# The front of a hybrid encoder kernel rebuilt: x read in columns, first scores in row halves, the router and the first gather moved

## The chip, the core and the metric

The kernel runs on one core of one Trainium2 chip. Its five engines run unsynchronized and meet at semaphores: TensorE (PE) for products and transposes, VectorE (DVE), ScalarE (ACT), GpSimd (POOL), and SyncE (SP), whose queue issues nearly all transfers. The metric is device microseconds of one launch. Everything is float32.

## The reference

One encoder layer for 256 tokens of width 1024, then top-4-of-32 experts:

```python
h = rmsnorm(x, norm1_g)
z = h @ w_in                      # q, k, v of mixer A; latents of mixer B; two gates
o_a = dilated_mixture(qa, ka, va) # 8 heads of 64, softmax with a distance bias
o_b = mla(latents ...)            # 8 heads, low-rank q / kv, rotary part of 32
merged = sigmoid(ga) * (o_a @ w_a_out) + sigmoid(gb) * (o_b @ w_b_out)
x = x + merged @ w_o
h2 = rmsnorm(x, norm2_g)
logits = h2 @ w_router + b_router # top 4 of 32, softmax over the four
x = x + sum(gate * expert(h2))    # w_gate_up 1024x2048, clamped SwiGLU, w_down 1024x1024
out = rmsnorm(x, final_g)
```

## The kernel before, in words

The weights stream through a ring in SBUF of 24 slots of 1 MB (128 partitions x 2048 words). The front (all that comes before the experts) needs 27 slot loads, `FRONT`: latent 2, qk 4, v 2, uq, uk, uv, gates 8, out 4, wo 4; they use slots 0 to 15 in turn (`LATE = 16`), while slots 16 to 23 hold activations. Each of the 32 experts takes 12 slots (8 up, 4 down), so the ring holds two experts, and there are 32 x 12 = 384 expert slot loads. TensorE counts each slot it has finished with in `freed`; SP's queue is in order and waits for that count ahead of each load that reuses a slot (L350 for the front, L362 for single expert slots, L393 for groups of four). The SP program says which expert slots of the first turn come when: 11 to 15, 0, 1, then 16, 17 after mixer A's and B's scores, 2, 18, 19, 3 to 6, 20, then 7 to 10 as the wo slots come free, 21, 22 after the last router product (`part_done`), 23 after the sum banks have been opened (`opened`). After that the second turn's loads wait for the experts' own products.

The front in TensorE's order. x comes in rows; ACT and DVE square it, POOL takes the power -0.5, DVE scales x to `xs`, and PE transposes `xs` 16 times (L1039) into `hT` (h in columns: 8 tiles k of 128 x 256), on whose way out of PSUM `norm1_g` is multiplied in. Then the latent product (16 products of 416 columns, L1051), q and k (64 of 256 columns, L1061), v (16 of 512 columns, L1116) with the first two heads' scores in between. A float32 product is two MATMUL instructions, so the views count twice as many. Mixer A then runs pair by pair of heads, p = 0 to 3: for each head PE transposes the probabilities (`turn_probs`, L1089) and makes the scores of the head two further on (`scores`, L1080: per head two products over all 128 rows, of a q with the other head's 64 rows zeroed, `qmT`), then a piece of mixer B's projections (L1130, L1134) and the product with v (`attend`, L1101). DVE adds the bias and takes the maximum (`maxes`, L764), then normalizes (`norms`, L778), and takes the output (L783); ACT makes the exponentials; POOL builds each head's bias. Then mixer B's scores and the gates, both output projections, and the merge.

The end of the front: `merged @ w_o` in 32 products of 512 columns (`project`, L1249): first both halves of token tile t = 0, then t = 1, n = 0, then t = 1, n = 1. Between them `turn_rows` transposes the new x of t = 0 (L1225) and `route` makes the router's product with the router weights stationary and four row groups of the result side by side, which `add_parts` folds into rows. For t = 1 this comes after the last `project`. Then `choose` (top 4 of the logits), a product that counts the tokens per expert, `pick` (which token goes to which place), and `gather_first` (32 MATMUL, L1300), which puts the tokens of the first two experts into columns. `open_sums` (L1244) puts the residual into the four banks (0 to 3) in which the experts' outputs add up, by a product with the identity.

## Time and profile before

| what | value |
|---|---|
| time, median of 3 runs | 1134.76 us (1134.4 to 1135.06) |
| time of the profiled execution | 1134.09 us |
| its span | 1132.3 us |
| PE busy / DVE / ACT / POOL | 1091.9 / 223.8 / 125.4 / 30.3 us |
| moved by DMA | 434.61 MB, 384 GB/s over the span |
| chain that ended last | PE 65%, DMA 32% |

The span is the profiled execution from its first to its last record; 1.8 us of its time lie around it. PE's busy time is modelled and counts matmuls that overlap, so it says where PE has work and not that it is at its peak.

### The profile page before, as it was taken

What the parts mean: (1) busy time and instruction counts of PE and PEld (TensorE: products, weight loads), DVE (VectorE), ACT (ScalarE), POOL (GpSimd) and SP (SyncE); (2) the same over time, 40 slices, a digit from 0 to 9 for tenths busy, and PEclk for the clock granted to TensorE, in tenths of its full rate; (3) what the DMA queues carried; (4) which work ended last, traced back from release to release, by engine and by line L of the source; (5) the groups of instructions that cost most, each with busy time, mean ns of one, the idle gap of its engine ahead of it and who ended that gap; (6) DMA issues with size and microseconds to landing.
All of it is one profiled execution on the core that took longest, in us unless ns stands there. A gap on an engine that the chain in (4) does not pass through costs nothing.

```text
span 1132.3 us, 12526 instructions
## 1 busy us (share of the span) xinstructions
PE 1091.9 (96%) x5278; PEld 482.5 (43%) x5279; DVE 223.8 (20%) x549; ACT 125.4 (11%) x271; POOL 30.3 (3%) x43
## 2 busy tenths in 40 slices
PE   7999999999999999999999999999999999999996
PEld 5858887443333333333333333333333333333332
DVE  1264213331111111111111121111111111111112
ACT  1053111210000000000000010000000000000001
POOL 1250000000000000000000000000000000000000
PEclk9999999999999999999999999999999999999999
DMA  9934366399999999999999999999999999999995
GB/s 362 411 144 168 130 222 233 144 396 421 432 432 432 429 431 433 431 432 433 432 431 431 435 428 429 439 428 429 438 428 431 435 429 431 434 429 431 417 421 232
DMA packets 31484, 434.61 MB, mean 384 GB/s; under 512 B 6944, under 2 KB 7200, under 8 KB 9440
## 3 DMA queue, kind: packets, MB, share of 16 engines
q1 hardware_dynamic: 26960, 430.33, 90.1%
q10 hardware_dynamic: 4496, 3.87, 1.1%
q8 instruction: 22, 0.36, 0.1%
q14 instruction: 6, 0.05, 0.0%
HBM read 433.14 MB, written 1.05 MB: 383 GB/s over the span
## 4 chain that ended last, share of the span: by engine, by line
PE 65%; DMA 32%; DVE 1%; ACT 1%; issue 0%; POOL 0%; DVEq 0%; SPq 0%; POOLq 0%
DMA ring<-in_up 32%; PE ps L1352 26%; PE ps L1366 11%; PE ps L1172 5%; PE ps L1300 3%; PE ps L1374 3%; PE ps L1186 2%; PE ps L1249 2%; PE ps L1061 2%; PE ps L1361 2%; PE ps L1116 1%; PE ps L1080 1%; PE ps L1051 1%; PE ps L1336 1%; PE ps L1330 1%; PE ps L1089 1%
## 5 line engine op out<-in xcount | busy, mean ns | idle before, releaser
L1352 PE MATMUL ps<-ring,work 128*64 128x512 f32 x2048 | 470.7, 605 | 20.2 <-DMA ring<-in_up 20.2
L1352 PEld LDWEIGHTS ps<-ring,work 128*64 128x64 f32 x2048 | 141.8, 138 | 317.8 <-issue 283.8
L1366 PE MATMUL ps<-ring,work 128*64 128x512 f32 x1024 | 226.8, 595 | 1.6 <-DVE work L977 1.6
L918 DVE TENSOR_SCALAR work<-ps 128x512 f32<-128x512 f32 x32 | 22.1, 691 | 698.1 <-PE ps L1352 698.1
L1366 PEld LDWEIGHTS ps<-ring,work 128*64 128x64 f32 x1024 | 70.6, 137 | 133.7 <-issue 128.0
L1300 PEld LDWEIGHTS ps<-work 128*128 128x128 f32 x512 | 61.8, 191 | 24.0 <-issue 22.7
L1300 PE MATMUL ps<-work 128*128 128x128 f32 x512 | 70.3, 281 | 0.5 <-DVE work L904 0.5
L1374 PE MATMUL ps<-work 64*128 64x512 f32 x264 | 65.6, 615 | 0.7 <-ACT work L658 0.7
L1172 PE MATMUL ps<-work,ring 128*128 128x256 f32 x256 | 56.6, 379 | 0.0
L631 ACT ACTIVATE work<-ps 128x256 f32<-128x256 f32 x33 | 12.7, 383 | 355.5 <-PE ps L1336 355.5
L1172 PEld LDWEIGHTS ps<-work,ring 128*128 128x128 f32 x256 | 48.5, 190 | 6.6
L658 ACT ACTIVATE work<-ps 128x512 f32<-128x512 f32 x32 | 19.1, 597 | 212.0 <-PE ps L1366 212.0
L1374 PEld LDWEIGHTS ps<-work 64*128 64x128 f32 x264 | 22.7, 186 | 43.1 <-issue 41.5
L653 ACT ACTIVATE work<-work 128x512 f32<-128x512 f32 x32 | 20.2, 630 | 163.6 <-DVE work L915 163.6
L1361 PE MATMUL ps<-work 32*64 32x512 f32 x256 | 34.8, 613 | 0.0
L635 ACT ACTIVATE work<-ps 128x512 f32<-128x512 f32 x31 | 18.5, 597 | 93.5 <-PE ps L1300 93.5
L1249 PE MATMUL ps<-ring 128*128 128x512 f32 x64 | 28.5, 595 | 0.0
L1186 PE MATMUL ps<-ring 128*128 128x256 f32 x128 | 28.1, 380 | 0.0
L500 POOL TENSOR_TENSOR sums<-sums,eps 128x1 f32<-128x1 f32 x4 | 2.2, 552 | 956.9 <-DVE sums L847 956.9
L1061 PE MATMUL ps<-work,ring 128*128 128x256 f32 x128 | 27.8, 379 | 0.0
L977 DVE COPY work<-ps 128x512 f32<-128x512 f32 x32 | 22.1, 691 | 26.6 <-PE ps L1330 26.6
L1061 PEld LDWEIGHTS ps<-work,ring 128*128 128x128 f32 x128 | 24.3, 190 | 3.6 <-issue 0.3
(157 smaller groups left out, 520.9 us busy)
## 6 DMA issues: line engine op xcount, KB each, us to landing
ring<-in_up SPq DMA_DIRECT2D x52, 4096.0 KB, 45.2
ring<-in_down SPq DMA_DIRECT2D x26, 4096.0 KB, 44.1
ring<-in_up SPq DMA_DIRECT2D x48, 1024.0 KB, 10.8
ring<-in_down SPq DMA_DIRECT2D x24, 1024.0 KB, 10.6
ring<-in_front SPq DMA_DIRECT2D x22, 1024.0 KB, 17.2
ring<-in_front SPq DMA_DIRECT2D x2, 832.0 KB, 7.5
ring<-in_x SPq DMA_DIRECT2D x2, 512.0 KB, 4.2
ring<-in_x ACTq DMA_DIRECT2D x1, 1024.0 KB, 4.8
```

The source lines that it names most:

```text
L653: act.activation(sig, gate_c, ACT.Sigmoid, scale=ALPHA).then_inc(sig_ready, 1)
L918: return dve.tensor_scalar(up_c, ps[:, UP, :], LIMIT, -LIMIT, ALU.min, ALU.max)
L977: dve.tensor_copy(actT, ps[:, MIX, :]).then_inc(actT_ready, 1)
L1061: last = pe.matmul(ps[:, c // 2, c % 2 * SEQ:(c % 2 + 1) * SEQ], w[:, k % 2, c * P:(c + 1) * P], hT[:, k, :], start=k == 0 and c % 2 == 0, ...
L1172: last = pe.matmul(ps[:, 6 + g % 2, c * SEQ:(c + 1) * SEQ], w[:, k, c * P:(c + 1) * P], hT[:, k, :], start=k == 0, stop=k == KT - 1)
L1186: last = pe.matmul(ps[:, d % 4, m * SEQ:(m + 1) * SEQ], w[:, c, d % 4 * P:(d % 4 + 1) * P], oT[:, 4 * m + c, :], start=c == 0, stop=c == 3)
L1249: return pe.matmul(ps[:, 4 + 2 * t + n, :], gateT[:, k, t * P:(t + 1) * P], w[:, k % 2, n * BANK:(n + 1) * BANK], start=k == 0, stop=k == ...
L1300: return pe.matmul(ps[:, bank, q * 2 * CAP:(q + 1) * 2 * CAP], h2[:, t, k * P:(k + 1) * P], pick[:, t, :], start=first, stop=last, skip_gr ...
L1352: last = pe.matmul(ps[n * CAP:(n + 1) * CAP, bank, :], x, w[bank - GATE][:, n * BANK:(n + 1) * BANK], start=k == 0, stop=k == KT - 1, skip ...
L1361: pe.matmul(ps[n * CAP:(n + 1) * CAP, bank, :], expert_row[rows, b, :], up_bias[rows, :], start=False, stop=False, skip_group_check=True)
L1366: last = pe.matmul(ps[n * CAP:(n + 1) * CAP, Y, :], lhs(actT, k), w[:, n * BANK:(n + 1) * BANK], start=k == 0, stop=k == KT - 1, skip_grou ...
L1374: return pe.matmul(ps[:, n, :], gatedT[rows, b, t, :], y_e[rows, :], start=False, stop=False, skip_group_check=True)
```

## The change

It makes several edits in the front and leaves the experts' products as they are.

1. **x in columns.** The host gives x a second time, transposed, with four norm weights packed ahead of it (`x_cols`, 1.07 MB, read in three parts straight into `hT`). DVE multiplies `norm1_g` in. The latent product runs on columns that are not yet normalized; the row of 1/rms comes from a product of ones with a diagonal matrix (bank 6) ahead of k = 7, and DVE multiplies it into `hT` for all that follows. The latents are scaled by row later. The 16 transposes and the small column loads of norm weights go.
2. **Warm-up.** Nine products of ones with ones ahead of everything.
3. **Queues.** SP issues the x parts, latent slot 0 in two halves, the rows of x and the tables; ACT issues none of them.
4. **Scores of mixer A in row halves.** q is kept for a pair of heads, and the two heads' products use rows 0 to 63 and 64 to 127, into banks 0 and 1; `scores_a` makes both heads of a pair at once.
5. **Sums.** They lie in banks 4 to 7, where the w_o product was; ACT copies the residual in.
6. **Router and gather.** The router's product has the rows of x stationary, in order of k, and gives logits directly; for t = 1 half of it, and half of the first gather of t = 0, lie between the last `project` products; the picks are built per token tile.

```diff
+        squared = view("a", 0, TT, D)
+        diag = view("a", 3072, TT, P)
+        all_ones = view("a", 3328, P)
+        qT = view("a", 0, HEADS // 2, SEQ)
...
+        GATE, UP, Y, MIX, SUM = 0, 1, 2, 3, 4
...
+            def x_part(n):
+                a, z = ((0, COLS + 2 * SEQ), (COLS + 2 * SEQ, COLS + 4 * SEQ), (COLS + 4 * SEQ, COLS + 8 * SEQ))[n]
+                sp.dma_start(work[:, a:z], x_cols[:, a:z]).then_inc(s_xT[n], 16)
+            x_part(0)
+            dst, src = front[0]
+            sp.dma_start(dst[:, 0:2 * LATENT], src[:, 0:2 * LATENT]).then_inc(s_half, 16)
+            x_part(1)
+            sp.dma_start(dst[:, 2 * LATENT:], src[:, 2 * LATENT:]).then_inc(loaded[0], 16)
+            x_part(2)
             for t in range(TT):
                 sp.dma_start(xrow[:, t:t + 1, :], x_rows[:, t:t + 1, :]).then_inc(s_x[t], 16)
...
+            sp.dma_start(const[:, :], table[:, 0:fixed_width]).then_inc(s_ident, 16)
             for n, (dst, src) in enumerate(front):
+                if n == 0:
+                    continue
                 if n >= LATE:
                     sp.wait_ge(freed, n - LATE + 1)
                 sp.dma_start(dst, src).then_inc(loaded[n % LATE], 16)
+                if n == FIRST["qk"]:
+                    sp.dma_start(tables, table[:, fixed_width:front_width]).then_inc(s_const, 16)
+                if n == FIRST["qk"] + 3:
+                    sp.dma_start(bias_tables, table[:, front_width:table_width]).then_inc(s_tab, 16)
+                if n == FIRST["gates"] + 2:
+                    sp.dma_start(router_w, w_router[0].rearrange("(k p) e -> p k e", p=P)).then_inc(s_mid, 16)
+                    sp.dma_start(router_b, b_router[0:1, :].to_broadcast([P, E])).then_inc(s_mid, 16)
...
-            sp.wait_ge(part_done, TT)
+            sp.wait_ge(logit_done, TT)
             expert_load(0, 22)
             sp.wait_ge(opened, 1)
+            sp.wait_ge(h2_ready, 2 * TT)
             expert_load(0, 23)
...
+            pool.memset(all_ones, 1.0).then_inc(ones_set, 1)
...
-            pool.wait_ge(hT_ps, 4)
-            pool.memset(qmT, 0.0).then_inc(cleared, 1)
...
+            def open_sums(t, n):
+                return act.activation(ps[:, SUM + 2 * t + n, :], xrow[:, t, n * BANK:(n + 1) * BANK], ACT.Copy)
+            x2_square(0, 0)
+            x2_square(0, 1)
+            act.wait_ge(x2T_ps, 2)
+            act.activation(x2T[:, 4:8, 0:P], ps[:, 1, :].rearrange("p (a b) -> p a b", a=4), ACT.Copy).then_inc(x2T_a, 1)
+            open_sums(0, 0)
+            open_sums(0, 1)
+            x2_square(1, 0)
+            open_sums(1, 0)
+            x2_square(1, 1)
+            open_sums(1, 1).then_inc(opened, 1)
...
+            for k in range(KT):
+                if k in (0, 2, 4):
+                    dve.wait_ge(s_xT[k // 2], 16)
+                dve.tensor_scalar(hT[:, k, :], hT[:, k, :], g1[:, k:k + 1], None, ALU.mult).then_inc(hT_ready, 1)
+            dve.wait_ge(s_ident, 16)
...
+                dve.tensor_scalar(diag[:, t, :], ident, sums[:, 2 + t:3 + t], None, ALU.mult).then_inc(diag_ready, 1)
+            dve.wait_ge(row_ready, 1)
+            for j in range(4):
+                dve.wait_ge(*((hT_read, 1), (freed, 1), (hT_read, 2), (freed, 2))[j])
+                dve.tensor_tensor(hT[:, 2 * j:2 * j + 2, :], hT[:, 2 * j:2 * j + 2, :], ps[:, 6, 0:SEQ].unsqueeze(1).to_broadcast([P, 2, SEQ]),
+                                  ALU.mult).then_inc(hT_normed, 1)
...
+                last = dve.tensor_scalar(qT[:, 2 * j:2 * j + 2, :], ps[:, j, :].rearrange("p (a b) -> p a b", a=2), SCALE_A, None, ALU.mult)
...
+                    if k >= 2:
+                        dve.wait_ge(pT_ps, k - 1)
...
+            first_picks(0)
+            normed(0, 1)
             take_x2T(1)
-            normed(0, 1)
-            residual(1, 1)
+            residual(1, 1, slice(0, SEQ))
+            residual(1, 1, slice(SEQ, BANK))
+            take_last_x2T(0)
+            take_last_x2T(1)
             dve.wait_ge(x2_sq, 4)
             mean_square(1).then_inc(ms, 1)
             choose(1)
             normed(1, 0)
...
+            first_picks(1)
...
+            pe.wait_ge(ones_set, 1)
+            for n in range(9):
+                pe.matmul(ps[:, 7, 0:P], all_ones, all_ones, start=True, stop=True)
             for k in range(KT):
-                if k % 2 == 0:
-                    pe.wait_ge((hT_v, hT_a)[k // 4], k // 2 % 2 + 1)
-                if k % 4 == 0:
+                pe.wait_ge(hT_ready, k + 1)
+                if k == 0:
+                    pe.wait_ge(s_half, 16)
+                if k in (2, 4):
                     arrived(FIRST["latent"] + k // 4)
                 w = slot(FIRST["latent"] + k // 4, 4, LATENT)
+                if k == 7:
+                    pe.wait_ge(ones_set, 1)
+                    for t in range(TT):
+                        pe.wait_ge(diag_ready, t + 1)
+                        last = pe.matmul(ps[:, 6, t * P:(t + 1) * P], all_ones, diag[:, t, :], start=True, stop=True)
+                    last.then_inc(row_ready, 1)
                 for t in range(TT):
                     last = pe.matmul(ps[:, 4 + t, 0:LATENT], hT[:, k, t * P:(t + 1) * P], w[:, k % 4, :], start=k == 0, stop=k == KT - 1)
+                if k % 4 == 1:
+                    last.then_inc(hT_read, 1)
...
+            def scores_a(p):
+                for t in range(TT):
+                    for o in range(2):
+                        rows = slice(o * HD, (o + 1) * HD)
+                        last = pe.matmul(ps[:, o, t * SEQ:(t + 1) * SEQ], qT[rows, p, t * P:(t + 1) * P], kT[rows, p, :], start=True, stop=True)
+                        if t == TT - 1:
+                            last.then_inc(s_done, 1)
...
-                    if k + 2 < HEADS:
-                        scores(k + 2)
+                    if k % 2 == 0 and k + 2 < HEADS:
+                        scores_a(p + 1)
...
+            def route(t, ks):
+                for k in ks:
+                    last = pe.matmul(ps[:, (GATE, Y)[t], 0:E], x2T[:, k, t * P:(t + 1) * P], router_w[:, k, :], start=k == 0, stop=k == KT - 1)
+                    if k == KT - 1:
+                        last.then_inc(logit_done, 1)
...
-                    route(0, 0)
-                    route(0, 1)
+                    pe.wait_ge(x2T_v, 1)
+                    pe.wait_ge(x2T_a, 1)
+                    route(0, range(KT))
             last.then_inc(wo_done, 1)
-            add_parts(0)
             for k in range(KT):
                 last = project(1, k, 1)
                 if k % 2:
                     last.then_inc(freed, 1)
+                if k == 1:
+                    pe.wait_ge(chosen_ready, 1)
+                    pe.matmul(ps[:, UP, 0:E], before, chosen[:, 0, :], start=True, stop=True).then_inc(count_done, 1)
                 if k == 3:
                     turn_rows(1, 0)
-            open_sums(0, 0)
-            turn_rows(1, 1)
-            route(1, 0)
-            route(1, 1)
-            counts = ps[:, GATE, P:P + (TT + 1) * E]
-            pe.wait_ge(chosen_ready, 1)
-            add_parts(1)
...
-            open_sums(0, 1)
+                if k == 5:
+                    pe.wait_ge(pick_ready, 1)
+                    gather_first(0, range(0, 4))
+                if k == 6:
+                    pe.wait_ge(x2T_v, 2)
+                    route(1, range(0, 4))
+            turn_last_rows(0)
+            turn_last_rows(1)
+            pe.wait_ge(x2T_v, 3)
+            route(1, range(4, 6))
+            pe.wait_ge(x2T_v, 4)
+            route(1, range(6, 8))
+            gather_first(0, range(4, 8))
+            pe.matmul(ps[:, UP, E:2 * E], ones, chosen[:, 0, :], start=True, stop=False)
             pe.wait_ge(chosen_ready, 2)
...
-            open_sums(1, 0)
...
+            pe.matmul(ps[:, UP, E:2 * E], before, chosen[:, 1, :], start=False, stop=True).then_inc(count_done, 1)
+            for t in range(TT):
+                last = pe.matmul(ps[:, Y, E:2 * E], ones, chosen[:, t, :], start=t == 0, stop=t == TT - 1)
+            last.then_inc(count_done, 1)
+            pe.wait_ge(pick_ready, 2)
+            gather_first(1, range(0, 4)).then_inc(gathered_low, 1)
+            gather_first(1, range(4, 8)).then_inc(gathered, 1)
```

## Rows read from the trace of the kernel before

**Rows 1.** Stages by window: us; busy us (instructions) of each engine, granted PE clock, DMA share, GB/s.

```profile
67.24:89.87 22.63, 22.17 (x113) 13.86 (x112) 15.94 (x52) 15.84 (x42) 12.60 (x12) 1.00 0.43 143
...
200.00:215.78 15.78, 15.78 (x60) 7.60 (x59) 3.94 (x14) 1.93 (x5) 0.56 (x1) 1.00 0.00 0
...
232.00:236.00 4.00, 4.00 (x18) 1.09 (x17) 2.50 (x11) 0.00 (x0) 0.00 (x0) 1.00 0.84 309
...
232.79:650.00 417.21, 417.08 (x2083) 154.85 (x2084) 69.35 (x165) 33.88 (x62) 0.00 (x0) 1.00 1.00 428
650.00:1106.00 456.00, 434.69 (x2110) 158.25 (x2106) 71.06 (x160) 34.39 (x63) 0.00 (x0) 0.98 1.00 430
1106.00:1132.30 26.30, 16.44 (x76) 5.18 (x76) 7.12 (x14) 3.98 (x11) 1.10 (x2) 0.95 0.54 217
```

**Rows 2.** The chain that ended last: start us, us, engine, line.

```profile
11.22 12.44 PE ps L1051 x32
23.66 27.63 PE ps L1061 x128
...
55.37 1.73 PE ps L1080 x8
...
191.56 17.17 PE ps L1249 x40
...
211.32 0.57 PE ps L1233 x16
...
224.77 0.22 PE ps L1289 x2
...
228.16 3.84 PE ps L1300 x32
...
248.95 1.92 PE ps L1374 x8
...
767.16 47.57 DMA ring<-in_up
...
825.44 47.59 DMA ring<-in_up
```

**Rows 3.** SP's queue around the experts' start: start us, us to the last issue.

```profile
215.78 0.33 SPq L362 DMA_DIRECT2D ring<-in_up  x1
217.50 15.72 SPq L362 DMA_DIRECT2D ring<-in_down  x6
234.77 14.55 SPq L362 DMA_DIRECT2D ring<-in_up  x8
```

**Rows 4.** Windows of the first 13 us, columns as in rows 1.

```profile
0.00:11.02 11.02, 3.71 (x17) 3.35 (x19) 4.12 (x11) 2.85 (x7) 1.41 (x7) 1.00 0.84 287
...
4.00:6.00 2.00, 0.00 (x0) 0.00 (x0) 0.86 (x3) 0.82 (x3) 0.36 (x1) 1.00 0.99 242
...
11.02:13.00 1.98, 1.98 (x4) 0.99 (x4) 0.31 (x1) 1.46 (x4) 1.72 (x1) 1.00 1.01 426
```

**Rows 5.** Timeline of PE: eight transposes early, and eight later.

```profile
7.12 1.94 PE L1039 MATMUL ps<-const,ring 128*128 128x128 f32 x8 [7.12 <-DVE ring L723]
...
208.57 1.04 PE L1225 MATMUL ps<-const,ring 128*128 128x128 f32 x8
```

**Rows 6.** Timeline of DVE in mixer A, end of one pair of heads.

```profile
68.74 0.42 DVE L764 CUSTOM_DVE_ANT_0 ring<-ps,ring 128x256 f32<-128x256 f32 x1 [6.64 <-PE ps L1080]
...
74.46 0.41 DVE L783 COPY ring<-ps 128x256 f32<-128x256 f32 x1
75.09 0.42 DVE L764 CUSTOM_DVE_ANT_0 ring<-ps,ring 128x256 f32<-128x256 f32 x1 [0.22 <-PE ps L1080]
```

**Rows 7.** Timeline after the last product with w_o.

```profile
221.38 0.69 DVE L838 TENSOR_TENSOR ring<-ring,ps 128x512 f32<-128x512 f32 x1 [2.09 <-PE ps L1249]
...
223.96 0.29 DVE L854 COPY work<-ps 128x128 f32<-128x128 f32 x1 [0.94 <-PE ps L1233]
224.39 0.38 PE L1240 MATMUL ps<-const,work 128*128 128x32 f32 x2 [0.51 <-DVE work L854]
```

More of the change, by code:

```diff
@@ L874, in normed, with build_places, first_picks @@
                                          op0=ALU.mult, op1=ALU.mult).then_inc(h2_ready, 1)
+            def build_places(r):
+                return dve.tensor_scalar(places[:, :, r * E:(r + 1) * E], struck[:, :, 0:E], -float(1 + CAP * r), None, ALU.add)
+            def first_picks(t):
+                dve.wait_ge(chosen_ready, t + 1)
+                dve.wait_ge(count_done, t + 1)
+                stepped(dve.scalar_tensor_tensor(out=struck[:, t, 0:E], in0=ps[:, UP, t * E:(t + 1) * E], scalar=1.0, in1=chosen[:, t, :],
+                                                 op0=ALU.add, op1=ALU.mult))
+                step_wait()
+                stepped(dve.tensor_scalar(places[:, t, 0:E], struck[:, t, 0:E], -1.0, None, ALU.add))
+                step_wait()
+                for b in range(PAIR):
+                    last = dve.tensor_scalar(pick[:, t, b * CAP:(b + 1) * CAP], slots, places[:, t, b:b + 1], None, ALU.is_equal)
+                last.then_inc(pick_ready, 1)
             residual(0, 0)
@@ L1109, in _ @@
                     pe.wait_ge(k_ready, 1)
-                    scores(0)
-                    scores(1)
+                    scores_a(0)
                 if k % 4 == 0:
@@ L1261, in _, with picked, gather_first @@
             last.then_inc(wo_done, 1)
+            def picked(bank, q, k, t, first, last):
+                return pe.matmul(ps[:, bank, q * 2 * CAP:(q + 1) * 2 * CAP], h2[:, t, k * P:(k + 1) * P], pick[:, t, :], start=first, stop=last,
+                                 skip_group_check=True)
+            def gather_first(t, ks):
+                for k in ks:
+                    if k % 4 == 0:
+                        pe.wait_ge(h2_ready, 2 * t + k // 4 + 1)
+                    last = picked((GATE, MIX)[k // 4], k % 4, k, t, t == 0 and k % 4 == 0, t == TT - 1)
+                return last
             pe.wait_ge(router_ready, 1)
-            pe.wait_ge(s_const, 32)
+            pe.wait_ge(s_const, 16)
             for k in range(KT):
@@ L1295, in _ @@
-            pe.matmul(counts[:, 2 * E:3 * E], ones, chosen[:, 1, :], start=False, stop=True, skip_group_check=True).then_inc(count_done, 1)
-            open_sums(1, 0)
-            def picked(bank, q, k, t, first, last):
-                return pe.matmul(ps[:, bank, q * 2 * CAP:(q + 1) * 2 * CAP], h2[:, t, k * P:(k + 1) * P], pick[:, t, :], start=first, stop=last,
-                                 skip_group_check=True)
-            def gather_first():
-                for t in range(TT):
-                    for k in range(KT):
-                        if k % 4 == 0:
-                            pe.wait_ge(h2_ready, 2 * t + k // 4 + 1)
-                        last = picked((MIX, Y)[k // 4], k % 4, k, t, t == 0 and k % 4 == 0, t == TT - 1)
-                        if t == TT - 1 and k == 3:
-                            last.then_inc(gathered_low, 1)
-                last.then_inc(gathered, 1)
+                if k == 5:
+                    pe.wait_ge(pick_ready, 1)
+                    gather_first(0, range(0, 4))
@@ L1373, in scatter @@
                 rows = slice(half * CAP, (half + 1) * CAP)
-                return pe.matmul(ps[:, n, :], gatedT[rows, b, t, :], y_e[rows, :], start=False, stop=False, skip_group_check=True)
-            pe.wait_ge(pick_ready, 1)
-            gather_first()
-            open_sums(1, 1).then_inc(opened, 1)
-            pe.wait_ge(over_ready, 1)
+                return pe.matmul(ps[:, SUM + n, :], gatedT[rows, b, t, :], y_e[rows, :], start=False, stop=False, skip_group_check=True)
             pe.wait_ge(down_bias_in, 32)
@@ L1419, in experts @@
                     following = not (static and e >= E - PAIR)
+                    if static and e == 0:
+                        pe.wait_ge(opened, 1)
                     pe.wait_ge(y_ready, e + 1)
@@ L1424, in experts @@
                         if b == 0:
-                            pe.wait_ge(pick_ready, i * (UNROLL // PAIR) + (pair + 2))
+                            pe.wait_ge(pick_ready, i * (UNROLL // PAIR) + (pair + 3))
                         pe.wait_ge(clamped2, e + 1)
```

204 lines of the change are left out of this document (78 added, 126 removed).

## The prediction

> **What bounds the kernel now.** I read the stages first. From 200.00 to 215.78 us the DMA engines move nothing while PE is always busy. From 232.79 us to the end of the experts the DMA share is 1.00 at 428 to 430 GB/s, and PE's busy time falls behind the window only after 650 us [rows 1]. The chain names PE up to about 650 us and the up slots after that; one turn of 24 slots takes 825.44 - 767.16 = 58.28 us there, 2.428 us a slot [rows 2]. So PE is ahead of the stream, eats up the two experts that the ring holds, and then waits. What ends the kernel is the stream, and what counts is when it starts for good. SP's queue shows it: slot 7 is issued at 215.78 us, after a long silence, and with it the last 367 of the 384 expert slots (17 are in by then) [rows 3]. 215.78 + 367 x 2.428 = 1106.9 us, and the stage of full DMA ends near there, followed by a tail of 26.3 us that the change leaves alone [rows 1]. About 2 us more are lost on the way.
>
> So an edit is worth what it moves the issue of slot 7 (second product pair of the last w_o half, `project(1, 1, 1)`), plus what it does to the gaps in the stream between there and 236 us. Up to 215.78 us it is PE's order that sets the time, with DVE close behind it in mixer A.
>
> **Start, to the q/k product.** Before, q/k begins at 23.66 us [rows 2]. After, PE needs no rows, transposes or 1/rms for k = 0 to 6; it needs latent slot 1 for k = 4 to 7. In SP's queue there stand ahead of its end: x columns 1.07 MB, latent slots 1.70, x rows 1.05, tables 0.12, together 3.93 MB. Before, 287 GB/s x 11.02 us = 3.16 MB came by 11.02 us, and 426 GB/s after that [rows 4], which puts 3.93 MB at 12.8 us. The window at 242 GB/s holds the column load of `norm1_g`, four bytes at a time; without it some 0.37 MB more, 0.9 us, so 12.0. I add 0.8 for completion and for smaller transfers and take 12.8 (bounds 12.0 and 14.0). From there PE has eight products of 416 columns: 27.63 us / 128 = 0.216 us for an instruction of 256 columns [rows 2] makes 0.351 for 416, so 16 x 0.351 = 5.6, and the two products with the diagonal 4 x 0.108 = 0.4: q/k starts at 18.8. The gain is 23.66 - 18.8 = **4.8 us** (3.6 to 5.6).
>
> What must hide: DVE's eight multiplications by g1 and its squares (x's last rows are in near 10 us, the diagonal by 13.5, k = 7 wants it at 17.0); its four products of 128x512 with the row, 0.69 each as other products of that size [rows 7], of which the first is due in the 1.4 us of k = 7 and the rest one per 6.9 us of q/k. If the diagonal were late, PE would stand, and q/k behind it. The warm-ups (18 instructions at about 0.24 us) end near 5 us, when the first x part and half slot are in. They are there for PE's pace: eight transposes took 1.94 us at 7.12 us and 1.04 us later [rows 5], though the page's granted clock says 1.00 (2.4 GHz) both times. With half the pace for two or three us more, k = 0 to 3 still end by about 12 us, inside the wait for slot 1, so I cost the pace at nothing; without that cover it costs up to 3.4 us (a rival below).
>
> **First scores in halves.** `scores(0)` and `scores(1)` take 1.73 us on the path. The experts' scatter, also over 64 rows in turn, takes 1.92 us for four products of 512 columns, so 0.96 for 256 [rows 2]. I take a gain of **0.7** (0 if the halves don't overlap, 0.8 at best).
> The Trainium skill, TensorEngine Tiling (Array Packing), Key Properties, speaks against it: changing the tiling mode drains the array. The scatter's 1.92 us stand against 1.73 for the same columns at the pace of the full array, so about 0.2 for the change; by that the four products cost 1.05 and the gain is 0.7, by plain halving 0.8.
>
> **Mixer A.** PE loses 0.7 us of work in each of the next three pairs, but DVE works from 68.74 to 74.46 + 0.41 = 74.87 for one pair and the next begins at 75.09: 6.13 us of work in a period of 6.35 [rows 6]. DVE is busy 15.9 of the 22.6 us in this stage, nearly all of it in these periods [rows 1]. So each of two periods can shrink by 0.22 only, and the first scores end 0.1 later since both heads come at once: **0.3** (0 to 1.0). The new wait of `maxes` for the transposes of the head two before is met in DVE's own order; behind it stand the exponentials and everything of the next pair. From 87 to 191 us PE is never idle and nothing changes.
>
> **w_o and the stream's restart.** The order from 191.56 us [rows 2] stays up to the router. There eight products with the rows stationary cost 0.22 each (as the counting product, 224.77 us), 1.76 us, for 0.57 and a folding product of 0.22 before [rows 2]: slot 7 comes 1.0 later against the start of w_o. Behind it: a counting product 0.22, half a gather (3.84 / 4 = 0.96), half a router 0.9 [rows 2], so the last w_o product ends 2.9 later, slots 8, 9, 10 are issued 1.2, 1.2 and 3.1 later, slot 22 (now `logit_done`) 2.9 later. After the last product, however, the chain to the experts is shorter: before, it runs from 221.38 to 232.79, 11.4 us [rows 1, 7]. Out of it go half of the gather (1.92), `open_sums` between gather and experts (0.86), the copy and product that fold the router's parts (0.29 + 0.38, [rows 7]) and some 0.6 by cutting the last residual in two. That makes 7.4 us. So the experts begin 41.3 - 1.2 = 40.1 us after the start of w_o. Slot 23, gated by `opened` and now `h2_ready`, goes at 38.9 in place of 41.3, and the second turn's first slot at 42.2 in place of 43.2 (234.77 us [rows 3]).
>
> Now the stream: at 2.43 us a slot, the six slots before 23 cover 25.5 to 40.1 before, then DMA waits for slot 23; the window 232 to 236 us has 309 GB/s [rows 1]. After, they cover 26.5 to 41.5 with about 0.4 of waiting for slot 10, and slot 23 is there in time. The end of the second turn's first slot falls at 46.5 in place of 47.5. Gain **1.0** (from -1.0, if the old gap cost nothing, to +1.5). ACT's copies into the banks (0.6 each) stand behind its squares; they are done 2 us before slot 23 needs them. The new `h2_ready` wait holds up all of the second turn's loads, and it is met at 38.9, by DVE.
>
> **Nothing.** Fewer entries in ACT's queue, no `qmT` clearing, other bank numbers, the extra 1.07 MB (2.5 us of DMA, in a front in which DMA later stands idle for tens of us; if the idle time were gone it would cost those 2.5).
>
> **Sum.** 4.8 + 0.7 + 0.3 + 1.0 = 6.8 us. Against the profiled execution's own 1134.09 us (span 1132.3 and 1.8 around it) that is 1127.3. The median of the runs is 0.67 above that execution, so I predict **1128.0 us**; with the steps' bounds, 1125.5 to 1130.5.
>
> **Rivals.**
> - *PE stays at half pace through the first products.* k = 0 to 3 are 16 instructions, 0.70 each instead of 0.35, from 5.0 us to 16.2; then 6.0: q/k at 22.3 and a gain of 1.4 for 4.8, 1131.4 us in all. For it: the warm-ups end before x arrives for certain. Against it: before, with PE at work since 7.12 us [rows 5], the slow pace was over near 13 us (only 4 instructions of 416 columns in 1.98 us up to 13.00 [rows 4]), and here PE is at work from about 1.1 us. The Trainium skill, TensorE: Matmul & The Clock Gate, What's actually happening, has an idle array fall back to 1.2 GHz; by that any pause after the warm-ups is the danger. Chance 0.16.
> - *More than forecast.* Slot 1 by 12.0, mixer A's periods following PE (3 x 0.7), the old gap wholly gone: 5.6 + 0.7 + 2.1 + 1.5 = 9.9, so 1124.9 us. Against it: DVE's 6.13 in [rows 6]. Chance 0.13.
> - *No change.* PE waits between w_o products for `chosen_ready` or `pick_ready`, and `freed` with it: 4.6 us of waiting bring it within 0.2%, all of 6.8 give 1134.8. The chain of `choose` has some 2 us of slack there. Chance 0.07.
> - *Slower: the stream's pace.* The tensors in HBM and the buffers behind the ring are placed anew. 6.8 + 2.3 us over 367 slots are 0.025 us a slot, 1.0%, from which point it decides; at 1.1% the time is 1137.8. The two long stages already differ by 0.5% (428, 430) [rows 1]. Against it: rows, sizes and the ring stay. Chance 0.07.
>
> The forecast itself has 0.57. Within 0.2% (2.3 us, about what a measurement of this kernel can tell from no change) lie the third and a little of the first. Range 1124.0 to 1132.0: it takes in both neighbours and leaves the last two. Faster 0.86, same 0.07, slower 0.07.
>
> **What would show it.** q/k's first product near 18.8 us and latent slot 1 landing near 12.8; PE's pace full before 12 us; the scores of a pair in about 1.0 us; DVE without gaps in mixer A, period 6.1; w_o's first product near 185.8 us; slot 7 issued near 211.0 (4.8 earlier) and no window below 400 GB/s after it; 58.3 us a turn; the tail the same 26 us. Wrong would be: PE waiting for `diag_ready` or for q/k slots, a turn of 58.6 or more, or idle time in the w_o stage.

## The result: 2 us faster, where 6.8 were forecast

The changed kernel takes 1132.35 us, median of 11 runs (1130.46 to 1134.51), against 1134.48 for the kernel before in the same session (11 runs, 1133.31 to 1136.6). The ratio is 0.9982, with a 95% interval of 0.9974 to 0.9990: 1.1 to 2.9 us less. The forecast was 1128.0. The profiled execution was one of the quick ones, 1130.97 us with a span of 1129.2, and its trace comes first.

The chain of the kernel after; it answers to [rows 2]. L1102 is the latent product, L1115 q and k, L1133 the scores, L1176 v, L1305 and L1299 the w_o and router products, L1415 the experts' up products.

```profile
5.18 9.79 DMA ring<-in_front
...
15.10 4.43 PE ps L1102 x12
...
21.37 27.63 PE ps L1115 x128
...
53.09 1.06 PE ps L1133 x8
54.15 10.50 PE ps L1176 x24
...
188.13 17.17 PE ps L1305 x40
...
207.89 1.70 PE ps L1299 x16
...
228.09 3.58 PE ps L1415 x16
...
1074.41 27.72 DMA ring<-in_up
...
1102.17 1.94 PE ps L1415 x8
```

The chain now begins with a transfer, latent slot 1, which releases PE at 15.10 us. q/k starts at 21.37 us, 2.3 earlier and not 4.8. The scores take 1.06 us, as forecast; v beside them takes 10.50 us for 10.30, so both together give 0.5. w_o starts at 188.13, 3.4 earlier.

SP's queue, for [rows 3]:

```profile
213.14 0.33 SPq L392 DMA_DIRECT2D ring<-in_up  x1
215.08 11.98 SPq L392 DMA_DIRECT2D ring<-in_down  x6
230.00 14.55 SPq L392 DMA_DIRECT2D ring<-in_up  x8
```

Slot 7 goes 2.6 us earlier, the second turn's first slot 4.8 earlier. The windows, with the columns of [rows 1], for [rows 1, 4]:

```profile
3.00:6.00 3.00, 2.41 (x12) 2.15 (x12) 0.61 (x2) 0.00 (x0) 0.00 (x0) 1.00 0.94 250
11.02:15.00 3.98, 2.55 (x8) 1.09 (x6) 1.88 (x8) 1.45 (x4) 0.99 (x2) 1.00 1.02 424
...
232.00:236.00 4.00, 4.00 (x21) 1.43 (x22) 1.35 (x7) 0.38 (x1) 0.00 (x0) 1.00 1.03 432
228.10:650.00 421.90, 421.90 (x2114) 158.03 (x2114) 74.09 (x174) 34.52 (x63) 0.00 (x0) 1.00 1.01 430
650.00:1102.00 452.00, 429.28 (x2078) 154.82 (x2076) 67.15 (x154) 33.72 (x61) 0.00 (x0) 0.98 1.00 430
1102.00:1129.20 27.20, 16.44 (x76) 5.18 (x76) 7.12 (x14) 4.04 (x11) 1.10 (x2) 0.94 0.51 207
```

The gap of 232 to 236 us is gone (432 GB/s for 309), the stream's pace is what it was, and the last up slot lands at 1102.13 us for 1106.06, 3.9 earlier. The tail after it is 27.1 us long in place of 26.2; the difference is in the last transfers to the output.

The start, PE's timeline (in brackets the idle time ahead of a group and what ended it). First the profiled execution above:

```profile
1.01 4.21 PE L1085 MATMUL ps<-ring 128*128 128x128 f32 x18 [1.01 <-POOL ring L471]
5.81 7.76 PE L1102 MATMUL ps<-ring,work 128*128 128x416 f32 x16 [0.59 <-DMA ring<-in_front]
15.10 4.43 PE L1102 MATMUL ps<-ring,work 128*128 128x416 f32 x12 [1.52 <-DMA ring<-in_front]
```

The warm-ups end at 5.2 us, k = 0 to 3 take 7.76 us (at full pace 16 x 0.351 = 5.6; the slow pace early in them costs nothing, as they end before slot 1 is there), then PE waits 1.52 us for latent slot 1 and makes 12 instructions in 4.43 us. Most of the experiments turn on this pause.

### The profile page after: what moved, and what is told of

The parts are those of the page before. It is cut to its first block, busy times and chain, and to the rows that moved or that the text cites. A ratio compares the mean times of both kernels' runs of the same rounds, so it can differ in the third digit from the quotient of the medians.

```text
span 1129.2 us, 12532 instructions
## 1 busy us (share of the span) xinstructions
PE 1090.0 (97%) x5272; PEld 481.9 (43%) x5273; DVE 227.0 (20%) x563; ACT 125.1 (11%) x271; POOL 29.0 (3%) x43
## 4 chain that ended last, share of the span: by engine, by line
PE 63%; DMA 33%; DVE 2%; issue 0%; SPq 0%; ACT 0%; DVEq 0%; POOL 0%
DMA ring<-in_up 32%; PE ps L1415 26%; PE ps L1429 11%; PE ps L1232 5%; PE ps L1321 3%; PE ps L1437 3%; PE ps L1246 2%; PE ps L1305 2%; PE ps L1115 2%; PE ps L1424 2%; PE ps L1176 1%; DMA ring<-in_front 1%; PE ps L1399 1%; PE ps L1393 1%; PE ps L1140 1%; DVE ring L816 1%
## 5 line engine op out<-in xcount | busy, mean ns | idle before, releaser
L1415 PE MATMUL ps<-ring,work 128*64 128x512 f32 x2048 | 470.9, 605 | 21.7 <-DMA ring<-in_up 21.7
L1415 PEld LDWEIGHTS ps<-ring,work 128*64 128x64 f32 x2048 | 141.8, 138 | 318.8 <-issue 282.6
L970 DVE TENSOR_SCALAR work<-ps 128x512 f32<-128x512 f32 x32 | 22.1, 692 | 699.7 <-PE ps L1415 699.7
L1305 PE MATMUL ps<-ring 128*128 128x512 f32 x64 | 28.8, 596 | 0.0
L1115 PE MATMUL ps<-work,ring 128*128 128x256 f32 x128 | 27.8, 379 | 0.0
L1025 DVE COPY work<-ps 128x512 f32<-128x512 f32 x32 | 22.1, 692 | 26.7 <-PE ps L1393 26.7
L1115 PEld LDWEIGHTS ps<-work,ring 128*128 128x128 f32 x128 | 24.3, 190 | 3.6 <-issue 0.3
```

What stands on the lines that cost most here:

```text
L970: return dve.tensor_scalar(up_c, ps[:, UP, :], LIMIT, -LIMIT, ALU.min, ALU.max)
L1025: dve.tensor_copy(actT, ps[:, MIX, :]).then_inc(actT_ready, 1)
L1115: last = pe.matmul(ps[:, c // 2, c % 2 * SEQ:(c % 2 + 1) * SEQ], w[:, k % 2, c * P:(c + 1) * P], hT[:, k, :], start=k == 0 and c % 2 == 0, ...
L1305: return pe.matmul(ps[:, SUM + 2 * t + n, :], gateT[:, k, t * P:(t + 1) * P], w[:, k % 2, n * BANK:(n + 1) * BANK], start=k == 0, stop=k = ...
L1415: last = pe.matmul(ps[n * CAP:(n + 1) * CAP, bank, :], x, w[bank - GATE][:, n * BANK:(n + 1) * BANK], start=k == 0, stop=k == KT - 1, skip ...
```

## Experiments

Each was timed in five rounds beside the kernel before, whose medians there were 1134.1 to 1134.4 us. Kernels below are the changed one with an edit, unless said otherwise.

### The same kernel once more

> The changed kernel once more, to separate what is the kernel's from what is one execution's. Theory 1 (the forecast's first term was mis-sized: latent slot 1 lands late and holds the q/k product): the q/k product starts at 21.4 us again, within 0.3, and slot 7 is issued at 213.1; the time is 1132.3 within 1. Theory 2 (the front gained what was forecast in most executions and the profiled one was an outlier): q/k starts near 19 us. Theory 3 (the tail gave back 0.8 us): the time from the last up slot's landing to the end of the span is 27.0 us again, not 26.2 as before the change.

1131.62 us (1129.56 to 1135.05), ratio 0.9976 [0.9967, 0.9985]. This time the slowest execution was the profiled one, 1135.05 us. Its timeline of PE at the start, and the window of the first 30 us (columns as in [rows 1]):

```profile
5.76 6.03 PE L1102 MATMUL ps<-ring,work 128*128 128x416 f32 x16 [0.55 <-DMA ring<-in_front]
15.33 6.11 PE L1102 MATMUL ps<-ring,work 128*128 128x416 f32 x12 [3.54 <-DMA ring<-in_front]
```

```profile
0.00:30.00 30.00, 24.89 (x86) 17.27 (x88) 9.62 (x32) 4.30 (x15) 6.19 (x16) 0.94 0.94 365
```

PE was quicker through k = 0 to 3 (6.03 us), so it waited longer (3.54), and after that wait the 12 instructions took 6.11 us in place of 4.43. The granted clock of the 30 us is 0.94 here, 1.00 in the trace before; from 15 to 21 us alone it is 0.72 here, between the two levels of 2.4 and 1.2 GHz, and 1.00 there. q/k began at 23.11 us on this timeline, where the first trace has 21.20 (the chain counts from a little later, 21.37); neither the 21.4 nor the 19 us of the expectation. Of the 1.9 us, 0.2 are a later landing of slot 1 and 1.7 the pace behind the pause. Being early costs more than it gives.

### Latent slot 1 ahead of x's rows and the table

```diff
             x_part(2)
+            dst, src = front[1]
+            sp.dma_start(dst, src).then_inc(loaded[1], 16)
...
-                if n == 0:
+                if n < 2:
```

> Latent slot 1 is issued ahead of the rows of x and the table. Theory 1: 1.17 MB less stand ahead of it, at 420 GB/s 2.8 us, so it lands at 12.2 in place of 14.96 us. The rows of x land 2.0 us later (14.6), the diagonal is ready near 17.8, k = 7 is reached near 16.6 and waits; q/k starts at 19.7 in place of 21.4, and the kernel ends 1.7 us earlier, near 1130.7. Rival (the landing doesn't set q/k's start, the product's pace does): q/k within 0.3 us of 21.4, time unchanged.

1129.36 us (1127.48 to 1131.44), ratio 0.9960 [0.9947, 0.9974]: 2.3 to 3.0 us better than the changed kernel. PE's timeline and SP's queue:

```profile
5.70 10.65 PE L1104 MATMUL ps<-ring,work 128*128 128x416 f32 x28 [0.48 <-DMA ring<-in_front]
16.83 0.92 PE L1101 MATMUL ps<-ring 128*128 128x128 f32 x4 [0.48 <-DVE ring L756]
...
18.98 11.39 PE L1117 MATMUL ps<-work,ring 128*128 128x256 f32 x52
```

```profile
210.91 0.33 SPq L394 DMA_DIRECT2D ring<-in_up  x1
```

No pause: all 28 instructions of k = 0 to 6 run through in 10.65 us. Now the diagonal is late by 0.48 us, a wait that the prediction listed. q/k at 18.98 us comes before the expected 19.7, and the time lies under the expected 1130.7. With slot 7 at 210.91 us this is where the prediction had the changed kernel itself (18.8 and 211.0), by another order of the queue. Against the changed kernel's trace the order moves q/k by 2.2 us, waiting and pace together.

### x and latent slot 0 each in one transfer

```diff
+            sp.dma_start(work[:, 0:COLS + 8 * SEQ], x_cols[:, 0:COLS + 8 * SEQ]).then_inc(s_xT[0], 16)
...
+            sp.dma_start(dst, src).then_inc(loaded[0], 16)
```

> x in columns comes in one transfer and latent slot 0 in one, in place of five. Theory 1a (the transfers with rows of 1 to 3 KB move fewer bytes in the first 6 us): bandwidth from 3 to 6 us rises from 240 to near 400 GB/s, slot 1 lands about 1 us earlier (14.0) and q/k starts at 20.4; 0.9 us less in all. The first product starts later (8.5 instead of 5.8 us), at 0.37 us an instruction the 16 end at 14.4, so it is nearly hidden. Theory 1b (the start-up of the DMA engines is slow whatever the rows): slot 1 lands at 15.0 again, the first products end after it, and the time is 0 to 1 us longer.

1132.16 us (1131.76 to 1134.16), ratio 0.9982 [0.9973, 0.9991], the same as the changed kernel. Window and PE's first group:

```profile
3.00:6.00 3.00, 2.22 (x11) 1.93 (x10) 0.27 (x1) 0.00 (x0) 0.00 (x0) 1.00 1.00 403
```

```profile
8.22 12.71 PE L1097 MATMUL ps<-ring,work 128*128 128x416 f32 x28 [3.00 <-DMA ring<-in_front]
```

The same bytes come at 403 GB/s in place of 250. But PE starts at 8.22 us after 3.00 us of waiting and needs 12.71 us for 28 instructions; q/k is at 22.61. The expected 20.4 us is missed: the gain in bandwidth is lost to the later first product and the pace.

### 256-byte alignment of the columns

`COLS = 64` in place of 20, so that each part begins on 256 bytes.

> The changed kernel with 64 words of norm weights ahead of x instead of 20, so that x in columns starts at a multiple of 256 bytes in DRAM and in SBUF. If the odd offset slows the first transfers (240 GB/s between 4 and 6 us), slot 1 lands 0.5 to 1 us earlier and the time is 0.5 to 1 us less. Rival (they are slow for the number or shape of transfers, or for the start itself): slot 1 at 15.0 and no change.

1131.85 us (1130.0 to 1134.76), ratio 0.9981 [0.9972, 0.9991]. 3 to 6 us still have 251 GB/s, slot 1 releases PE at 15.90 us. Alignment isn't the cause of the slow stretch.

### Without the warm-ups

The nine products of ones are left out; nothing uses their result.

> The nine warm-up products are left out (they compute nothing that is used). If they set TensorE's pace: the first 16 instructions of the latent product take 0.70 us each, 11.2 in all, from 5.8 to 17.0 us, 2.0 past slot 1's landing, and q/k starts 2.0 us later, at 23.4: 1134.3 us. If their effect lies in the wait for slot 1: the first 16 end by 15 us and nothing changes.

1131.32 us (1130.01 to 1133.21), ratio 0.9977 [0.9968, 0.9986]. k = 0 to 3 take 7.57 us from 5.72 us, PE waits 1.36 for slot 1, q/k starts at 20.77. So the warm-ups bring nothing that these runs can show.

### Eight products of ones ahead of k = 4

> Eight more products of ones with ones stand between k = 3 and k = 4 of the latent product, where TensorE otherwise idles until slot 1 lands (1.5 us in one trace of the changed kernel, 3.5 in the other, after which 12 instructions took 4.43 and 6.11 us). Theory (the pause costs pace): with 1.7 us of filler PE pauses under 2 us, the 12 instructions take 4.4 us or less, q/k starts by 21.4, the median falls by 0.3 to 1.0 us and the spread of the executions shrinks. Rival (the landing alone counts): same median and spread as the changed kernel, 1131.6 to 1132.4.

```diff
+                if k == 4:
+                    for n in range(8):
+                        pe.matmul(ps[:, 7, 0:P], all_ones, all_ones, start=True, stop=True)
```

1130.97 us (1129.66 to 1131.84), ratio 0.9973 [0.9963, 0.9982]. In this trace k = 0 to 3 took 6.07 us, the quick kind that elsewhere waited 3.2 us or more; here 1.95 us of it were filled, the wait was 1.38 and the 12 instructions took 4.46. The runs lie within 2.2 us of each other, those of the changed kernel within 4.1 and 5.5. The median is 0.7 to 1.4 lower, though the intervals overlap, and only one trace with the filler was taken.

### The parts by themselves

The kernel before with one part of the change: the row-half scores; the end of the front (router, gather, sums); the start (x in columns, queues, warm-ups).

> The kernel before with one part of the change alone: mixer A's scores in row halves, both heads of a pair at once. Read from the changed kernel's trace, it is worth 0.47 us at the first scores and 0.69 in mixer A: 1.2 us less, 1133.3. Forecast by its own terms: 0.7 + 0.3 = 1.0. Rival (only the x columns moved anything): 1134.4.

> The kernel before with the end of the front changed alone: banks, residual copied in by ACT, router on turned rows, early gather. The changed kernel's trace has slot 7 issued 0.8 us later against w_o's start and the last up slot landing 1.2 us earlier against slot 7's issue: 0.5 us less, 1134.0. The forecast had 1.0 less, 1133.5. Rival: the stream's gap was hidden anyway and the later slot 7 costs its 0.8, 1135.2.

> The kernel before with the start alone changed: x in columns, warm-ups, SP's queue; scores and end of the front as before. Forecast's term: 4.8 us less, 1129.6. By the changed kernel's traces: q/k starts between 21.4 us (short pause before slot 1) and 23.3 (long pause, then half pace), 0.4 to 2.3 us earlier than 23.7, so 1.3 us less in the middle, 1133.0, with the wide spread of the changed kernel (1.3 us and more). Rival (what the parts add up to, 2.4 whole less 1.9 for the halves less 0.4 for the end of the front): 1134.3.

Scores 1132.49 us, ratio 0.9991 [0.9982, 1.0000]; end of the front 1133.97, 0.9998 [0.9989, 1.0007]; start 1133.62, 0.9992 [0.9983, 1.0001]. No one of them differs from before beyond doubt. The start, which was to bring 4.8 us, brings 0.7 (-0.1 to 1.9). Its trace has the long pause: 12 instructions in 6.12 us after 3.35 us of waiting, q/k at 23.29.

### Longer rows, and the bias of mixer A on DVE

Both stand on the version with latent slot 1 first. The one brings x in two parts and slot 0 whole; in the other, one DVE operation makes a head's bias in place of two on POOL.

```diff
-                pool.tensor_scalar(bias_a[:, k % 2, :], dist, -2.0 ** (-8.0 * (k + 1) / HEADS), None, ALU.mult).then_inc(pool_step, 1)
...
-                pool.tensor_tensor(bias_a[:, k % 2, :], bias_a[:, k % 2, :], log_count, ALU.add).then_inc(biased, 1)
...
+                    stepped(dve.scalar_tensor_tensor(out=bias_a[:, b, :], in0=dist, scalar=-2.0 ** (-8.0 * (k + 1) / HEADS), in1=log_count,
+                                                     op0=ALU.mult, op1=ALU.add))
```

> On top of slot 1 first: x in columns in two transfers with rows of 4 KB, slot 0 whole with rows of 6.5 KB. One transfer each moved 400 GB/s from 3 to 6 us, five short-rowed ones 190 to 290. So the row's length and not the number of transfers counts: above 350 GB/s from 3 to 6 us here, first product at 6.5 (5.7 with short rows), no pause before slot 1, rows of x in by 13 and the diagonal by 16, q/k at 18.6 in place of 19.0. Rival (the number of transfers counts): bandwidth in between, q/k at 19.3 or later.

> On top of slot 1 first: the bias of mixer A is made by DVE in one instruction of 384 columns (about 0.6 us) in place of two by POOL (2.2 us). Theory (in mixer A DVE is the bound, and it is slowed by POOL: its normalizing pair of 256 columns takes 1.65 us beside POOL and 0.62 without): a pair of heads costs DVE 2 x 1.03 less and 2 x 0.6 more, so each of the periods of 6.0 shrinks by 0.8 until PE binds at 5.4 to 5.6; 1 to 2 us less than slot 1 first, near 1128. Rival (PE or ACT binds in mixer A): no gain, or 1.2 us per pair more.

> Slot 1 first, long rows and DVE's bias together. If they add: 1127.5, the lowest of all. If the gains overlap: that of the better one, 1128.5.

Longer rows 1129.96 us, 0.9964 [0.9951, 0.9976]; bias 1129.17, 0.9958 [0.9945, 0.9971]; both 1129.91, 0.9967 [0.9955, 0.9980]. None differs from 1129.36, so the expected gains (near 1128 and 1127.5 us) are not there. With longer rows 3 to 6 us have 383 GB/s, and PE's 28 instructions, begun at 6.57 us, take 10.01; q/k is 0.7 us earlier (18.26), too little to see in the runs. With the bias on DVE, the stretch from the end of v to mixer B's first product (its transposes, L1219 in the changed kernel) takes 22.15 us for 21.78.

### The end of the kernel

In these traces another pause showed. PE, ahead of the stream, waits for a group of four slots that comes in one transfer. In the changed kernel's trace a wait of 2.14 or 2.15 us stands eight times ahead of 16 up products between 690 and 1050 us; three times these take 3.65 us, five times 5.30 to 5.35, and in one of the five (723.2 to 728.5 us) the granted clock is 0.69. The stream hides this until the last turns. There, expert 29's up products wait for their second group. The timeline there, in the changed kernel, its second trace, and the kernel with only the end of the front changed:

```profile
1044.86 3.65 PE L1415 MATMUL ps<-ring,work 128*64 128x512 f32 x16 [2.15 <-DMA ring<-in_up]
```

```profile
1047.47 6.36 PE L1415 MATMUL ps<-ring,work 128*64 128x512 f32 x16 [3.69 <-DMA ring<-in_up]
```

```profile
1047.53 5.32 PE L1379 MATMUL ps<-ring,work 128*64 128x512 f32 x16 [2.14 <-DMA ring<-in_up]
```

A wait of 2.15 us is followed by full pace in one trace and by 1.7 us more in another; after 3.69 us it is 2.7 more. In the last two, PE and not a transfer ends the kernel: the chain names 48 up products where it had the last up slot. Several quick traces end so too (1130.48 us without the warm-ups), so it isn't a mark of a long execution. I first took the wait for that of the expert's first group, put five products into it, and split that group.

```diff
+                    if static and e == E - 3:
+                        for n in range(5):
+                            pe.matmul(ps[0:CAP, UP, :], homes(pair, 0)[:, b, 0, :], h2[:, 0, 0:BANK], start=True, stop=True, skip_group_check=True)
```

> Latent slot 1 first, and five products of 512 columns into a bank that is about to be overwritten, put before expert 29's wait for its first group of slots (about 2.1 us of waiting near 1042 us). Nothing of the result changes. Theory 1 (part of the missing gain is lost at the end: PE comes out of that wait at half pace in some executions, 5.3 or 6.4 us for 16 instructions in place of 3.65, and from there on PE and not the stream ends the kernel): the 16 instructions take 3.65, every execution ends like the quick ones, median 1128.0 to 1128.8, against 1129.4 without the products, and the executions lie within 2 us of each other. Rival (the executions differ in the stream itself, not in PE's pace): median 1129.0 to 1129.8 and a spread of some 4 us as before.

> The changed kernel with the same five products before expert 29's wait. Theory 1: median 0.5 to 1.2 lower than the changed kernel's 1131.6 to 1132.4, so 1130.4 to 1131.6; the spread from the pause before latent slot 1 stays. Rival: 1131.6 to 1132.4.

> The kernel before with the same five products before expert 29's wait. Theory 1 holds for it too: PE has only 0.2 us to spare against the stream in its last turn, so where the wait ends at half pace it loses as much. Median 1133.3 to 1134.2 against 1134.5. If it gains as much as the changed kernels do, the end is a general cost and no part of the missing gain; if it gains nothing and they do, the change put it there. Rival: 1134.5.

> Latent slot 1 first, and the group of four slots that expert 29 waits for loaded as four single slots, so that PE needs only the first of them to go on. Theory 1: PE no longer waits there (it was 2.1 us), the last three experts start 2 us earlier on PE, so that the stream alone ends the kernel: median 1127.6 to 1128.8 and a spread of about 2 us. Rival (the stream decides in every execution): no difference from 1129.4, spread some 4 us. The four single transfers could cost up to 0.5 us more than the one of four.

With the products: 1131.55 us on the version with slot 1 first, 0.9978 [0.9969, 0.9987]; 1134.46 on the changed kernel, 1.0003 [0.9994, 1.0012]; 1135.69 on the kernel before, 1.0016 [1.0007, 1.0025]. All three lose, by 2.2, 2.1 to 2.8 and 1.6 us, and the expectation fell in each. The timeline with slot 1 first says why:

```profile
1034.12 4.03 PE L1464 MATMUL ps<-work 128*64 128x512 f32 x9
...
1038.04 10.84 PE L1417 MATMUL ps<-ring,work 128*64 128x512 f32 x47
```

PE doesn't wait at this place, and nine of the ten instructions take 4.03 us, where 0.23 each, as in the up products, would be 2.1. The reason may be that all ten go to one half of the columns, whereas the up products alternate between halves; no run isolates it. The pause of 2.13 us is filled and some 2.2 us are added, and these come out in the time. So the failed experiment shows that PE has no slack over its last three experts, before the change either.

The group split at the wrong place gives 1130.34 us, 0.9966 [0.9954, 0.9978], no gain; its trace waits 3.79 us for the second group and goes on at half pace, 5.35 us for 16. The last two kernels split the second group, where the wait is:

```diff
+            return turn in (0, 1, TURNS - 1) or (turn == TURNS - 2 and PER_EXPERT + SPAN <= at < PER_EXPERT + 2 * SPAN)
...
+            for g in range(RING // SPAN):
+                if g == PER_EXPERT // SPAN + 1:
+                    for at in range(SPAN * g, SPAN * (g + 1)):
+                        fine_load(TURNS - 2, at)
...
```

> Latent slot 1 first, and the group that PE really waits for in expert 29 (its slots 4 to 7, the wait of 2.13 us that ends at 1042.05 us) loaded as four single slots. Theory 2 (from that wait on PE is in a tie with the stream: the last up slot lands 0.1 to 0.2 us after PE could use it, so whatever delays PE there, half pace above all, delays the end): PE goes on at once, is some 2 us ahead in the last two experts, and every execution ends by the stream: median 1127.8 to 1129.0, executions within 2.5 us. Rival (the stream itself differs between executions, PE's pace is a detail): 1129.4 and a spread of 4 us. A second rival: the pause only moves to the wait for the last up slots, and half pace there costs the same; median 1129 to 1130.

> The changed kernel with the same group loaded as four single slots. Theory 2: median 0.4 to 1.3 below the changed kernel's 1131.6 to 1132.4, so 1130.5 to 1131.7; what is left of its spread is the pause before latent slot 1. Rival: 1131.6 to 1132.4 and the spread of before.

1129.09 us (1128.56 to 1130.65), 0.9957 [0.9944, 0.9971], with slot 1 first; 1132.08 (1130.27 to 1134.02), 0.9979 [0.9970, 0.9988], on the changed kernel. PE's timeline in the first:

```profile
1093.48 1.94 PE L1424 MATMUL ps<-ring,work 128*64 128x512 f32 x8 [0.69 <-DMA ring<-in_up]
1095.97 1.94 PE L1424 MATMUL ps<-ring,work 128*64 128x512 f32 x8 [0.55 <-DMA ring<-in_up]
1098.47 1.94 PE L1424 MATMUL ps<-ring,work 128*64 128x512 f32 x8 [0.56 <-DMA ring<-in_up]
...
1100.95 1.94 PE L1424 MATMUL ps<-ring,work 128*64 128x512 f32 x8 [0.18 <-DMA ring<-in_up]
```

The pause is gone, PE is ahead and waits 0.2 to 0.7 us for each of the last slots, without loss of pace. In five executions the spread is 2.1 us for 4.0. The median is 0.3 lower, which these intervals don't resolve, and on the changed kernel nothing is gained: its trace there has the long pause at the start again (12 instructions in 6.12 us after 3.24). Of the fourteen traces with nothing changed at this place two lose pace there, the two shown above; the share among all executions is open.

The lowest medians are this one, the bias version and slot 1 first, 1129.1 to 1129.4 us, all ahead of both kernels.

## Why the prediction was wrong

**What bounds the kernel** was right. Slot 7 is issued at 215.78 us before, at 212.69 to 215.06 in eight traces of the changed kernel and its variants, and at 210.20 to 211.53 in seven with slot 1 ahead; the time of each profiled execution lies 917 to 921 us behind that.

**The start failed, in two steps.** "I add 0.8 for completion and for smaller transfers and take 12.8": slot 1 released PE at 15.10 us, outside the bounds of 12.0 to 14.0. The argument was that the 242 GB/s of [rows 4] came from `norm1_g`'s load and would go. The load went, and 3 to 6 us had 250 GB/s; whole transfers lifted that to 403, the alignment did nothing. The slow stretch belongs to the small parts and half slots; whether by their short rows or by their number isn't shown, as both changed together. The window up to 11.02 us has 275 GB/s, 3.03 MB, and the other 0.90 MB at 424 GB/s would be in by 13.1 us, if the bytes come in the queue's order; the transfer is done at 14.97, by this estimate some 1.9 us behind its bytes, so 0.8 was too little. The Trainium skill, DMA: Bandwidth & Descriptors, Anatomy of one DMA, gives one transfer on the GpSimd path a fixed cost of about 2.0 us, mostly completion; the 1.9 us, on SP's queue, agree. In the profiled execution this step is nearly the whole miss of the start: slot 1 came 2.3 us late and q/k 2.6. Besides, x's rows stood ahead of slot 1 in the queue, for no need.

The second is "so I cost the pace at nothing". The cover was a wait, and the wait itself costs the pace. Eight traces have the changed start and its pause (q/k by the timeline):

| k = 0 to 3, us | wait, us | next 12 instructions, us | granted clock, 15 to 21 us | q/k at, us | traces |
|---|---|---|---|---|---|
| 7.57 to 8.17 | 1.36 to 1.93 | 4.43 | 1.00 | 20.8 to 22.0 | 3 |
| 5.85 to 6.42 | 3.23 to 3.54 | 5.93 to 6.12 | 0.72 to 0.75 | 22.5 to 23.3 | 4 |
| 6.07, then 1.95 of ones | 1.38 | 4.46 | 1.00 | 21.0 | 1 |

The profiled execution was of the first kind; four of the seven without filler were of the second, in which q/k starts where four traces of the old start have it (22.1 to 23.5 us). The old start differs by execution as well, and the trace of [rows 2], from which the 4.8 us are counted, has the latest of the four. The four average 22.9 us, the seven 22.2: the 0.7 us that the start brings by itself, and less than the 2.3 between the two profiled executions. It is the mechanism of the first rival, PE at half pace, which came within 1 us of the result (1131.4) and had 0.16; but it sits after k = 3, where the rival had it in k = 0 to 3, and its price is 1.5 to 1.7 us and not 3.4. Behind the long wait the granted clock is a mean between 2.4 GHz and its half, behind the short one it is 2.4 GHz throughout. The Trainium skill, TensorE: Matmul & The Clock Gate, What's actually happening, has an idle array fall back to 1.2 GHz, and the prediction called any pause after the warm-ups the danger by it; the four traces with the long wait agree (0.72 to 0.75), while those with the short wait stayed at 1.00. That the cause is the pause is borne out by the version with slot 1 first: at most 0.32 us of pause ahead of k = 4 in seven traces, the 28 instructions through in 10.0 to 11.0 us, q/k at 18.3 to 19.6 us. Two of the seven are quick through k = 0 to 3 (5.94 and 6.21 us) and still go on at full pace (4.43).

**Scores**: 0.7 on their own rows (1.73 to 1.06), 0.5 with v. **Mixer A**: forecast 0.3, measured 0.7: from the end of v to mixer B's first product 22.47 us became 21.78. For [rows 6], DVE before, at the second head of the pair, and after, the outputs taken at the end of two pairs:

```profile
70.04 0.42 DVE L764 CUSTOM_DVE_ANT_0 ring<-ps,ring 128x256 f32<-128x256 f32 x1 [0.32 <-PE ps L1080]
```

```profile
71.91 0.41 DVE L821 COPY ring<-ps 128x256 f32<-128x256 f32 x1
...
77.88 0.41 DVE L821 COPY ring<-ps 128x256 f32<-128x256 f32 x1
```

The period is 5.97 us, under the 6.13 that the forecast took for its floor. The forecast counted those 6.13 us as work, but 0.32 of them are a wait for the second head's scores. Now both heads' scores come at once; in this stretch DVE is without gaps and is the chain's engine.

**w_o and the restart**: slot 7 comes 25.0 us after the start of w_o, forecast 25.2; the experts 39.96, forecast 40.1; the gap went. From slot 7's issue to the last up slot 889.0 us pass in place of 890.3, and with slot 7 itself 0.8 later against w_o, this term is worth 0.5 where 1.0 was forecast.

**The tail** was to stay the same. In this trace it is 0.8 longer; with slot 1 first it is 26.6 us, with the bias on DVE 26.2, so it differs by execution, and nothing here ties it to the change. What the prediction missed about it is that PE is within 0.2 us of the last up slot (the wait for it is 0.18 us in both traces), so that a loss of pace near 1045 us counts in full.

In the profiled execution the terms are 2.3 + 0.5 + 0.7 + 0.5 - 0.8 = 3.2, its span 3.1 shorter. With 0.7 for the start, as the averages of the traces have it, and without the tail, which differs by execution, they are 0.7 + 0.5 + 0.7 + 0.5 = 2.4; the medians are 2.1 and 2.8 apart in the two measurements. That rests on four and seven traces. What stays open is how much of the spread comes from the end: the second trace's slot 7 is 1.9 us later than the first's, and its time 4.1.

## What to carry to other kernels

Work that is finished early is worth nothing if it only lengthens the pause behind it: count the pause and the pace after it as a term. Look at more than one trace of a stage, of the kernel before the change too, before counting a gain from it. In a queue at the start, order transfers by which product needs them first, and count the completion behind the last byte (nearly 2 us here, by estimate). Where the end is a tie between PE and the stream, one late microsecond on either side is a late microsecond in the time.

## What the runs showed of the hardware

- The first transfers were slower in small parts with short rows: 250 GB/s between 3 and 6 us with rows of 2.0 to 3.3 KB (x's first parts, half slots), 383 with rows of 4.1 KB and 6.7 (x in two parts, slot 0 whole), 403 with 8.3 and 6.7 (both whole). The number of these transfers fell too, from five to three and two, so the two causes aren't told apart.
- After 1.4 to 1.9 us of waiting for slot 1 PE went on at full pace in all four traces; after 3.2 to 3.8 us, at either place, at half pace for a while in all six; after 2.1 us in one way or the other (in the changed kernel's trace at half pace in five cases of eight). The granted clock was 0.81 over the ten microseconds around the late pause of 3.69 us, a mean between 2.4 GHz and its half; it was 1.00 around that of 2.15.
- The granted clock doesn't show every slow stretch: in the changed kernel's trace PE's weight loads of the first products come 0.69 us apart up to 9.4 us and 0.35 apart from 9.9, and the window up to 11.02 us has 1.00.
- Ten instructions of 512 columns on one half of the columns took 0.4 us each; the up products, which alternate between halves, 0.23.
